# Transposed prefix tiles split into high and low parts by two GpSimd loads instead of by ScalarE and GpSimd passes

**Profile.** The page is one execution under the profiler, slowest core; times in us unless marked ns, Lnnn a source line. Parts: engine busy times, 40 slices in busy tenths (PEclk is TensorE's granted clock), DMA queues, the critical chain, the costliest instruction groups (busy, mean ns, idle before and its releaser), DMA issues.

```text
span 487.2 us, 7075 instructions; the slowest of 8 cores (477.4 to 487.2 us)
## 1 busy us (share of the span) xinstructions
PE 416.7 (86%) x2566; PEld 368.2 (76%) x2566; DVE 327.8 (67%) x525; ACT 255.8 (53%) x412; POOL 208.6 (43%) x166
## 2 busy tenths in 40 slices
PE   4969968777677769766997997999999999999994
PEld 4859856665566658654985786999999988888883
DVE  2566988899999999988473337676776653333324
ACT  2536568746464646532765435666666644343433
POOL 3665657455665566645113044322313232313133
PEclk9988999999999897987996797999999999999998
DMA  7953428633232322012565142575565657676632
GB/s 200 304 137 91 130 85 270 204 102 115 87 130 92 125 86 87 1 43 75 186 179 166 39 135 86 176 221 188 167 202 174 178 176 213 175 213 176 214 126 86
DMA packets 21206, 71.17 MB, mean 146 GB/s; under 512 B 3170, under 2 KB 3220, under 8 KB 21172
## 3 DMA queue, kind: packets, MB, share of 16 engines
q1 hardware_dynamic: 21172, 70.72, 46.8%
HBM read 69.66 MB, written 1.05 MB: 145 GB/s over the span
## 4 chain that ended last, share of the span: by engine, by line
PE 51%; DVE 24%; issue 8%; DMA 7%; ACT 4%; POOL 3%; SPq 1%; POOLq 0%; DVEq 0%; ACTq 0%
PE acc L112 15%; PE acc L113 15%; PE acc L114 15%; DVE y_sb L1020 13%; DMA w_raw<-w_units 7%; POOL qe L529 2%; PE acc L1692 1%; DVE la_lo L1169 1%; PE acc L1758 1%; PE acc L1759 1%; DVE diag L1211 1%; DVE hn L1370 1%; PE acc L1816 1%; ACT la_hi L750 1%; DVE fac L1065 1%
## 5 line engine op out<-in xcount | busy, mean ns | idle before, releaser
L511 POOL TENSOR_TENSOR w_lo<-w_raw,w_hi 128x1024 fp32r<-128x1024 f32 x37 | 89.2, 2410 | 174.2 <-ACT w_hi L679 174.2
L679 ACT ACTIVATE w_hi<-w_raw 128x1024 fp32r<-128x1024 f32 x94 | 99.3, 1058 | 97.1 <-PE acc L114 84.7
L1032 DVE TENSOR_TENSOR w_lo<-w_raw,w_hi 128x1024 fp32r<-128x1024 f32 x57 | 69.7, 1222 | 80.1 <-ACT w_hi L679 80.1
L1020 DVE SCALAR_TENSOR_TENSOR y_sb<-u_sb,cw_col,y_sb 128x256 f32<-128x256 f32 x120 | 82.6, 741 | 0.0
L112 PE MATMUL acc<-hT_hi,w_hi 128*128 128x256 f32 x240 | 68.0, 283 | 0.0
L114 PE MATMUL acc<-hT_hi,w_lo 128*128 128x256 f32 x240 | 67.9, 283 | 0.0
L113 PE MATMUL acc<-hT_lo,w_hi 128*128 128x256 f32 x240 | 67.9, 283 | 0.0
L112 PE MATMUL acc<-w_hi,ff_hi 128*128 128x512 f32 x128 | 49.8, 389 | 0.0
L113 PE MATMUL acc<-w_lo,ff_hi 128*128 128x512 f32 x128 | 49.8, 389 | 0.0
L114 PE MATMUL acc<-w_hi,ff_lo 128*128 128x512 f32 x128 | 49.8, 389 | 0.0
L551 POOL TENSOR_TENSOR xt_lo<-xt_raw,xt_hi 128x1024 fp32r<-128x1024 f32 x14 | 34.2, 2444 | 34.9 <-ACT xt_hi L714 34.9
(11 more groups left out here) (256 smaller groups left out, 971.4 us busy)
## 6 DMA issues: line engine op xcount, KB each, us to landing
w_raw<-w_units SPq DMA_DIRECT2D x94, 512.0 KB, 4.2
xt_raw<-x_tr SPq DMA_DIRECT2D x14, 512.0 KB, 3.3
xn_raw<-x_nat SPq DMA_DIRECT2D x14, 512.0 KB, 3.3
xo_raw<-x_own_tr SPq DMA_DIRECT2D x4, 288.0 KB, 7.9
kz_raw<-w_kz SPq DMA_DIRECT2D x4, 272.0 KB, 7.4
own_nat<-x_nat SPq DMA_DIRECT2D x2, 512.0 KB, 11.1
h_sb<-x_nat SPq DMA_DIRECT2D x2, 512.0 KB, 8.7
out<-hn SPq DMA_DIRECT2D x4, 256.0 KB, 2.1
```

Of the source, the lines that this page charges most:

```text
L511: nc.gpsimd.tensor_tensor(w_lo[:, slot, :], w_raw[:, slot, :], w_hi[:, slot, :].bitcast(F32), ALU.subtract).then_inc(w_lo_ok[slot], 1)
L679: nc.scalar.activation(w_hi[:, slot, :], w_raw[:, slot, :], ACT.Copy).then_inc(w_hi_ok, 1)
L1020: nc.vector.scalar_tensor_tensor(out=y_sb[:, j, :], in0=src, scalar=cw_col[:, j, k:k + 1], in1=y_sb[:, j, :], op0=ALU.mult, op1=ALU.add).t ...
L1032: nc.vector.tensor_tensor(w_lo[:, slot, :], w_raw[:, slot, :], w_hi[:, slot, :].bitcast(F32), ALU.subtract).then_inc(w_lo_ok[slot], 1)
```

**Timings so far.**

- time, median of 3 runs: 487.36 us (486.98 to 489.44)
- profiled execution, span of the slowest core: 487.2 us
- busy over the span: PE, DVE, ACT, POOL: 416.7, 327.8, 255.8, 208.6 us
- busy of 10 us, 144 to 154 us: PE, DVE, ACT, POOL: 7.27, 9.85, 5.66, 5.84 us, granted clock 1.00, DMA share 0.31
- busy of 10 us, 74 to 84 us: PE, DVE, ACT, POOL: 7.65, 8.47, 7.91, 7.86 us, granted clock 1.00, DMA share 0.94
- share of the chain that ended last: PE, DVE, DMA, ACT, POOL: 51%, 24%, 7%, 4%, 3%
- xt_lo on GpSimd: x14, 34.2 us, 2444 ns each
- xn_lo on GpSimd: x14, 35.7 us, 2554 ns each
- y_sb taps on DVE: x120, shortest 468, median 473, longest 2625 ns
- a small z operation on DVE (128x16, L1150, L1151, L1154): 221 to 228 ns

**Computes.**

```python
xn = rmsnorm(h, norm1_g)
proj = einsum('bsd,de->bse', xn, w_in)          # q, k, v, g, z and the two conv inputs
log_a = log_sigmoid(z @ w_gate_up + b_gate) / 16
# per chunk of 64 tokens
k_dec = ki * exp(b_last - bi)                   # b = cumsum(log_a)
new_state = exp(b_last) * state + einsum('bhcd,bhce->bhde', k_dec, vi)
```

**Change tried.** The raw transposed tile `xt_raw` is no longer read. GpSimd issues a load that rounds `x_tr` into `xt_hi`; ScalarE writes minus `xt_hi` into `xt_lo`, at the end of a step; GpSimd issues a second load that adds `x_tr` to `xt_lo`. GpSimd's `xt_lo` subtraction and SyncE's `xt_raw` load are gone. `prefix_k(n)` now waits for the second load.

```diff
             def load_prefix(n):
-                if n >= 2:
-                    sp.wait_ge(xt_lo_ok, n - 1)
-                else:
-                    sp.wait_ge(own_sq, TT)
-                sp.dma_start(xt_raw[:, n % 2, :], x_tr[tile_of(n)]).then_inc(xt_ld[n % 2], 16)
...
-            def xt_low(n):
-                pool.wait_ge(xt_hi_ok, n + 1)
+            def xt_high(n):
                 if n >= 2:
                     pool.wait_ge(k_pe, n - 1)
-                i = n % 2
-                nc.gpsimd.tensor_tensor(xt_lo[:, i, :], xt_raw[:, i, :], xt_hi[:, i, :].bitcast(F32),
-                                        ALU.subtract).then_inc(xt_lo_ok, 1)
+                nc.gpsimd.dma_start(xt_hi[:, n % 2, :], x_tr[tile_of(n)]).then_inc(xt_ld[n % 2], 16)
+
+            def xt_low(n):
+                pool.wait_ge(xt_neg_ok, n + 1)
+                nc.gpsimd.dma_start(xt_lo[:, n % 2, :], x_tr[tile_of(n)],
+                                    accum_op=ALU.add).then_inc(xt_lo_ld[n % 2], 16)
...
             w_lows(("v", 0), ("v", 1), ("v", 2))
+            xt_high(0)
+            xt_high(1)
             qe_levels(1)
             w_lows(("v", 3))
             xt_low(0)
             prefix_rstd(0)
             xt_low(1)
             prefix_rstd(1)
+            xt_high(2)
             xt_low(2)
             for n in range(1, NP + 1):
+                if n + 2 < NP:
+                    xt_high(n + 2)
                 if n + 1 < NP:
                     prefix_rstd(n + 1)
                 xn_low(n - 1)
...
-            def xt_high(n):
+            def xt_negated(n):
                 act.wait_ge(xt_ld[n % 2], 16 * (n // 2 + 1))
                 if n >= 2:
                     act.wait_ge(k_pe, n - 1)
-                nc.scalar.activation(xt_hi[:, n % 2, :], xt_raw[:, n % 2, :], ACT.Copy).then_inc(xt_hi_ok, 1)
+                nc.scalar.activation(xt_lo[:, n % 2, :], xt_hi[:, n % 2, :].bitcast(F32), ACT.Copy,
+                                     scale=-1.0).then_inc(xt_neg_ok, 1)
...
                 else:
-                    xt_high(n + 1)
+                    xt_negated(n + 1)
                 la_high(n - 1)
                 if n + 1 < NP:
-                    if n >= 2:
-                        xt_high(n + 1)
                     x_square(n + 1)
                 decays(n - 1)
                 if n < NP:
                     z_transposed(n)
                 xn_high(n - 1)
+                if n + 2 < NP:
+                    xt_negated(n + 2)
...
             def prefix_k(n):
-                pe.wait_ge(xt_lo_ok, n + 1)
+                pe.wait_ge(xt_lo_ld[n % 2], 16 * (n // 2 + 1))
```

More of the change, by code:

```diff
@@ L276, in hybrid_block @@
         xt_ld = [sem(f"xt_ld{i}") for i in range(2)]
+        xt_lo_ld = [sem(f"xt_lo_ld{i}") for i in range(2)]
         xn_ld = [sem(f"xn_ld{i}") for i in range(XN_RAW)]
@@ L334, in hybrid_block @@
         upd_ok = sem("upd_ok")
-        xt_hi_ok = sem("xt_hi_ok")
-        xt_lo_ok = sem("xt_lo_ok")
+        xt_neg_ok = sem("xt_neg_ok")
         sq_ok = sem("sq_ok")
@@ L480, in _ @@
                 load_unit(u)
-            sp.wait_ge(xt_lo_ok, NP)
             sp.wait_ge(tap_ok, NTAPS)
@@ L833, in _ @@
             w_high("v", 3)
-            xt_high(0)
+            xt_negated(0)
             act.wait_ge(conv_ev, 2 * CT)
@@ L848, in _ @@
                                      scale=rstd_own[:, t:t + 1]).then_inc(v_ok, 1)
-            xt_high(1)
+            xt_negated(1)
             for h in range(3):
```

**Effect.** The edit cost 1.2% of the run time.

The changed kernel takes 493.48 us (median of 4 runs, 492.45 to 498.03) against 488.31 us before (4 runs): 1.012 times the kernel before, 95% interval 1.006 to 1.018. Run again later it took 493.49 us against 489.61: 1.009, interval 1.006 to 1.013. It is about 1% slower, where 3% faster had been forecast. A ratio with an interval is estimated from the single runs, so it differs a little from the ratio of the two medians. The profiled execution took 493.16 us, its slowest core 491.4 us. In the rounds in which the kernel before took over 496 us the granted clock of cores 0 to 3 was lower (about 0.91, where it is 0.95 to 0.96 in the other rounds), so a time is read against the kernel before in the same rounds.

The account below looks back on a forecast made before the run. VectorE was taken to set the pace before, the round trip of loads after: 8.3 us a step on average gains 1.45 us x 12 = 17 us, the start gives back 3; 487.4 - 17 + 3 = 473 us, range 464 to 488.

Parts of the forecast that it names:

- The stall: VectorE's one-element-wide product, held by GpSimd's xt_lo subtraction; removing that saves about 1.85 us a step, 22 us in 12 steps.
- The load times: GpSimd's two loads per tile, priced by no row: 5 and 6 us, plus 1 us each to issue.
- The round trip: Per tile, load, negation, accumulating load, in two steps less one prefix product: 17 us in two steps, 8.6 a step.
- The slack of the softplus: ScalarE's 1.04 us negation, now ahead of the softplus, fits in 2.3 us of slack before VectorE's reader, if the load has landed.
- The start: From 74 to 84 us, DMA engines 94% busy, both loads of tiles 0 and 1 land late: some 3 us lost.
- The way to the other side: Accumulating load takes 10 us or more, steps 10.5 us, 6 us lost at the start: about 500 us; slower 0.12.

**Why the prediction was wrong.**

**The main cause.** The change freed VectorE of a stall of 1.9 us a step, and gave all of it back to the two loads that GpSimd issues for each tile, above all to the first, the high load. It lands 6.6 us after its issue in the median (6.9 us inside the loop, eight cores), where SyncE's load of as many bytes landed after 3.3. GpSimd issues in order: it comes to the next tile's high load only after this tile's low load, which waits for ScalarE's negation, which waits for this tile's high load. So one high load and one pass follow each other in most steps. From 95 to 205 us high loads make 62.1 of the 110 us of the chain of waits, mean of the eight cores, and low loads none. With a third buffer and the high load issued a step earlier they left that chain, and a step took 8.93 us. In the changed kernel a step of the prefix loop takes 9.80 us, and 9.79 before; that the two are so nearly equal is chance. What is left as a loss is ahead of the loop: the second load of tile 0 takes 10.2 us in a stretch where the DMA engines are 99% busy, and the first log decays start 5.5 us later, which answers to the 5.2 and 3.9 us by which the kernel was slower in its two sets of rounds.

**The stall, and what it is worth: right.** The prediction read that a product one element wide lasts 2.03 us because GpSimd's subtraction is under way, and put 1.85 us x 12 = 22 us on it. In the changed kernel it lasts 148 ns. With the kernel before and only the subtraction cut to one column from tile 2 on (which leaves out the low part of those tiles), every load kept, the kernel took 473.84 us against 496.34 in the same rounds, 22.5 us less, and a step 8.10 us where the prediction had 7.9 for VectorE alone. Its 9.85 us busy of every 10 was read in one stretch of 10 us; over the whole loop, 84 to 225 us, it is 135.5 of 141 us, 9.6 of every 10, and VectorE set the pace all the same. The Trainium skill has the rule behind it ("SBUF — State Buffer", section "SBUF: two separate sides"): a VectorE operation with two SBUF inputs and a GpSimd operation that reads SBUF need the same port pair, and the one that starts first holds it to its end. The trace agrees: the product started 0.43 us after the subtraction and ended 0.02 us after it.

**The load times: the step that failed.** The prediction took 5 and 6 us for the two loads, between the median and the worst time of the raw tile's load, and made 8.6 us a step of the round trip, 8.3 on average. Measured were 6.6 and 6.9 us. With the 1.06 us negation, 0.56 and 0.90 us of issue on GpSimd and the 3.1 us product the same sum gives 19.1 us in two steps, 9.6 us a step; the loop showed 9.80. Two things lengthen the loads, and runs show both. One is the addition: with the second load plain, the loads took 5.4 and 5.2 us and a step 8.86 us, ratio 0.981. The other is a second GpSimd load in flight. In the changed kernel a high load issued 1.15 us behind a low one landed after 8.46 us, and one issued alone at 90.60 us after 3.8; a low load took 5.3 us alone and 6.4 us with a high one in flight. Whether the two meet in GpSimd's one queue or in the DMA engines is not shown. The Trainium skill fits a GpSimd-issued load with 2.0 us plus its bytes at 436 GB/s ("DMA: Bandwidth & Descriptors", section "Anatomy of one DMA — SWDGE (gpsimd) path"). As an estimate that is 3.2 us for 512 KB. The load that had the queue to itself agrees nearly, at 3.8 us; those issued behind another took up to 8.9 us, and the measurement decides.

**The round trip: in part the wrong ring.** The prediction counted a round of two steps: high load, negation, low load, and the product that frees the buffer. That round was there, but it held only 30 of 87 high loads of the loop, on the eight cores, and by 1.1 us each in the mean. Only in 10 of the 30 had that product waited for its low load. Of the other 57 all but one were held by a round of one step that the prediction did not have: high load, negation, issue of the low load, high load of the next tile. On the chain of waits one pass through it takes 9.6 us in the mean. Priced with the prediction's own 5 us for the load, 1.04 for the pass and 1 us for each issue, that round takes 8.0 us, less than the 8.6 it had, so the times of the loads made the miss and not the missing round. But that the two-step sum with measured loads comes so near to the loop is in part luck: in most steps the low load was not what was waited for.

**The slack of the softplus: half right.** The prediction gave the negation 2.3 us of slack "if the load has landed". It had not: ScalarE waited 31.6 us for it in eleven steps, and VectorE 25.2 us for the softplus behind. But this is where the wait shows, not why it is there. With the negation moved behind the rounding of the log decays, VectorE waited 0.2 us for the softplus, TensorE waited 28.1 us for the low load instead (18.5 in the changed kernel), and the kernel took 0.999 of the one before.

**The start: right in kind, too small.** 3 us were put on it, 5.5 us came. With tiles 0 and 1 split the old way the first decays came 7.0 us earlier, the loop grew by 2.5 us, and the ratio was 1.005 (1.002 from cores 4 to 7 alone) instead of 1.009 to 1.012; those rounds were not the same and the runs spread over 9 us, so the share of the start in the loss is well shown by the traces and only roughly by the time.

**The way to the other side.** The prediction saw one: a low load of 10 us or more, with steps of 10.5 us, and 6 us lost at the start. Only the first low load took that long, and the 5.5 us at the start are near it. The loop needed less to lose the gain; loads near 7 us were enough, the high ones above all. The chance of slower, 0.12, was too low for a sum in which no row priced two of the terms.

**What stays open.** Why a load beside another takes longer is open, as said. Two attempts to give the round trip more time got back part of the 22 us: a third buffer alone took 0.989 of the kernel before, and with the second load issued early as well 0.988. In the last the chain of waits runs through the high loads again, because GpSimd issues both kinds in order behind the negation. Whether more buffers, or high loads issued ahead of the low ones that wait, would reach the 8.1 us step that the kernel had with the stall alone removed was not tried.

**What to carry to other kernels.**

When a pass is replaced by a load that must follow another load, count the ring from buffer free to buffer free, with every issue and pass in it, and compare it with the steps that the buffers allow. Then count the ring through the order in which one engine issues the loads: a load issued behind another that waits for a pass inherits that wait, however many buffers are free. The freed engine is worth its time only if both rings stay shorter than its step. Price such loads by a run: the same bytes took twice as long through GpSimd's queue with rounding and addition, and a load with another in flight took longer than one alone. Look separately at the first tiles, where the engines that move the data are full and nothing runs ahead.

**What the runs showed of the hardware.**

A load of 512 KB issued by GpSimd that adds to what is in its destination landed after 6.9 us in the median, and after 5.2 us without the addition. With no other GpSimd load in flight the same two took 5.3 and 3.7 us (inside the loop, eight cores). The sixteen DMA engines spent 65.8 us on the 28 loads, 14 of them adding, and 45.1 us on the same bytes without the additions. The issue of an adding load keeps GpSimd for 0.90 us and that of a rounding load for 0.56 us in the median. An issue did not hold VectorE's product as the subtraction had: on the eight cores the product ran 29 times during an issue, and each took 0.15 us.
